# Moving the low-part subtractions of the retention weights to GpSimd, and a normalisation scale from the gate stage into the retention stage

### What does this kernel compute?

```python
h = modulate(rmsnorm(x, norm_mix_g[l]), sh_m, sc_m)
proj = h @ w_in[l]
q, k, v, g_ret, b_cv, c_cv, u_cv, g_a, g_b = jnp.split(proj, split_pts, axis=-1)

q = rope(q.reshape(B, S, H, d), cos, sin)
k = rope(k.reshape(B, S, H, d), cos, sin) * (d ** -0.5)
v = v.reshape(B, S, H, d)
y_ret = head_layernorm(retention_chunkwise(q, k, v, log_gamma)).reshape(B, S, RET_WIDTH)
y_a = (jax.nn.silu(g_ret) * y_ret) @ ret_w_out[l]
...
y_b = (b_cv * conv) @ conv_w_out[l]

merged = jax.nn.sigmoid(g_a) * y_a + jax.nn.sigmoid(g_b) * y_b
x = x + gt_m[:, None, :] * (merged @ mix_w_out[l])
```

### What does the change do?

`low_on_pool` now also names the retention units 308 to 336, so 29 subtractions go from VectorE's queue to GpSimd's; the first three units stay on VectorE. In `retain`, the two reciprocals of a head (`r_factor`) move into the next head's first two score steps and its `r_end` from step 1 to step 2; the credits between pieces are 3.7, 6.4, 5.6 and 3.7 where they were 3.5, 6.0, 5.2, 4.4 and 1.4. `first_norm` goes into heads 0 and 1 and `r_first` into heads 2 and 3, out of the gate stage. The gate's temporaries are `TB[4]` and `TB[5]` in turn, not `TB[5]` and `TB[6]`.

```diff
@@ -48,7 +48,7 @@
 
 
 def low_on_pool(i):
-    return 5 <= i < U_WQ or U_WQ + 4 <= i < U_U
+    return 5 <= i < U_WQ or U_WQ + 4 <= i < U_U or U_RET + 3 <= i < U_RET + 32
 
 
 
@@ -637,18 +637,23 @@
                 if kb:
                     yield ("r_low", h, kb - 1)
                 yield ("r_decay", h, kb)
-                if kb == 1 and h:
+                if kb in (0, 1) and h:
+                    yield ("r_factor", h - 1, kb)
+                if kb == 2 and h:
                     yield ("r_end", h - 1)
-                yield 3.5
+                if h in (2, 3):
+                    yield ("r_first", 4 * (h - 2) + kb)
+                yield 3.7
             yield ("r_low", h, 3)
-            yield 6.0
+            yield 6.4
             yield ("r_values", h)
-            yield 5.2
+            if h < 2:
+                yield ("first_norm", h)
+            yield 5.6
             yield ("r_root", h)
-            yield 4.4
-            yield ("r_factor", h, 0)
-            yield ("r_factor", h, 1)
-            yield 1.4
+            yield 3.7
+        yield ("r_factor", 7, 0)
+        yield ("r_factor", 7, 1)
         yield ("r_end", 7)
 
     yield from project(0)
@@ -677,11 +682,6 @@
         yield ("gate_a", m)
         if m == 2:
             yield ("mod_end", 1)
-        if m < 2:
-            yield ("first_norm", m)
-        elif m < 6:
-            yield ("r_first", 2 * m - 4)
-            yield ("r_first", 2 * m - 3)
         if m == 7:
             yield from group(u + 1)
             yield ("gate_b", m)
@@ -2252,7 +2252,7 @@
                 tt(MG[:, m, :], P[4 * (m % 2) + 1][:, :], TB[2 + m % 2][:, :], ALU.mult).then_inc(s_ma, 1)
 
             def merge_b(m):
-                g = TB[5 + m % 2]
+                g = TB[4 + m % 2]
                 v.wait_ge(s_used, U_GATE + 4 * m + 4)
                 v.wait_ge(s_gb, m + 1)
                 tt(g[:, :], P[4 * (m % 2) + 3][:, :], g[:, :], ALU.mult).then_inc(s_mb, 1)
@@ -2649,7 +2649,7 @@
                 c.wait_ge(s_used, U_GATE + 4 * m + (2 if m == 7 else 3))
                 if m >= 2:
                     c.wait_ge(s_mg, m - 1)
-                e.activation(TB[5 + m % 2][:, :], P[4 * (m % 2) + 2][:, :], ACT.Sigmoid).then_inc(s_gb, 1)
+                e.activation(TB[4 + m % 2][:, :], P[4 * (m % 2) + 2][:, :], ACT.Sigmoid).then_inc(s_gb, 1)
 
             def merged(m):
                 c.wait_ge(s_mg, m + 1)
```

### What does the profiler show before the change?

How to read it: one execution, slowest core, us unless ns; L and a number is a source line. 1 busy time by engine, 2 the same in 40 slices (tenths; PEclk the granted TensorE clock), 3 DMA queues, 4 the chain that set the end, 5 groups by cost and what they waited for, 6 DMA issues and landing times.

```text
span 2531.0 us, 35040 instructions
## 1 busy us (share of the span) xinstructions
PE 2474.6 (98%) x13577; PEld 2236.6 (88%) x13593; DVE 1825.4 (72%) x3334; ACT 1064.8 (42%) x1585; POOL 483.3 (19%) x344
## 2 busy tenths in 40 slices
PE   8999899999999999999999999999999999999998
PEld 6788888899999998999999999787788888888887
DVE  7876577999999989688888887787786335533323
ACT  6555366345555555333333335444422223422222
POOL 3222165033322353233333310000000000000000
PEclk9999999999999999999999999999999999999999
DMA  4211344588988899999999983222275333233231
GB/s 167 68 60 43 117 142 160 182 305 329 331 302 301 309 398 365 362 377 365 367 368 364 363 315 128 75 84 96 93 265 188 100 100 108 75 100 98 89 105 42
DMA packets 191236, 519.12 MB, mean 205 GB/s; under 512 B 15896, under 2 KB 67096, under 8 KB 187872
## 3 DMA queue, kind: packets, MB, share of 16 engines
q1 hardware_dynamic: 154208, 382.66, 43.2%
q0 software_dynamic: 36864, 134.23, 14.6%
HBM read 464.34 MB, written 52.49 MB: 204 GB/s over the span
## 4 chain that ended last, share of the span: by engine, by line
PE 81%; DVE 11%; DMA 4%; ACT 3%; issue 2%; SPq 0%; DVEq 0%; ACTq 0%
PE P L1240 25%; PE P L1242 25%; PE P L1241 24%; DMA GB<-un,SI 3%; DVE wl L1696 2%; PE P L1584 1%; PE P L1247 1%; DVE GB L2000 1%; ACT wh L2326 1%; DVE T L1696 1%; DVE D L1696 1%; DVE RQ L2211 0%; DVE RW L1696 0%; DVE RU L1696 0%; DVE OE L1696 0%
## 5 line engine op out<-in xcount | busy, mean ns | idle before, releaser
L1240 PE MATMUL P<-XH,wh 128*128 128x512 f32 (+2 forms) x2272 | 851.1, 375 | 9.4 <-DVE wl L1696 6.7
L1242 PE MATMUL P<-XH,wl 128*128 128x512 f32 (+2 forms) x2272 | 824.8, 363 | 0.0
L1241 PE MATMUL P<-XL,wh 128*128 128x512 f32 (+2 forms) x2272 | 824.2, 363 | 0.0
L1696 DVE TENSOR_TENSOR wl<-raw,wh 128x1024 fp32r<-128x1024 f32 x418 | 506.4, 1219 | 39.5 <-ACT wh L2326 39.5
L2326 ACT ACTIVATE wh<-raw 128x1024 fp32r<-128x1024 f32 x458 | 480.7, 1052 | 127.2 <-PE P L1242 125.7
L1240 PEld LDWEIGHTS P<-XH,wh 128*128 128x128 f32 x2272 | 429.3, 189 | 56.4 <-DVE wl L1696 10.3
L1242 PEld LDWEIGHTS P<-XH,wl 128*128 128x128 f32 x2272 | 428.2, 188 | 48.0
L1241 PEld LDWEIGHTS P<-XL,wh 128*128 128x128 f32 x2272 | 429.2, 189 | 42.5 <-issue 1.9
L1240 PE MATMUL P<-AH,wh 128*128 128x384 f32 x1024 | 343.7, 336 | 2.2 <-DVE wl L1696 1.7
L1242 PE MATMUL P<-AH,wl 128*128 128x384 f32 x1024 | 342.2, 334 | 0.0
L1241 PE MATMUL P<-AL,wh 128*128 128x384 f32 x1024 | 342.2, 334 | 0.0
(11 more groups left out here) (326 smaller groups left out, 3211.1 us busy)
## 6 DMA issues: line engine op xcount, KB each, us to landing
raw<-wts SPq DMA_DIRECT2D x211, 512.0 KB, 3.6
raw<-ut SPq DMA_DIRECT2D x128, 512.0 KB, 6.6
raw<-vt SPq DMA_DIRECT2D x128, 512.0 KB, 9.7
hdram<-HID SPq DMA_DIRECT2D x64, 384.0 KB, 4.7
gdram<-GS SPq DMA_DIRECT2D x24, 1024.0 KB, 6.3
GI<-gdram SPq DMA_DIRECT2D x16, 1536.0 KB, 13.1
HI<-hdram SPq DMA_DIRECT2D x32, 768.0 KB, 11.8
AWC<-adat SPq DMA_DIRECT2D x64, 256.0 KB, 5.4
```

What stands on the lines that cost most here:

```text
L1240: e.matmul(bank, wh[:, w], H, start=start, stop=False)
L1241: e.matmul(bank, wh[:, w], L, start=False, stop=False)
L1242: return e.matmul(bank, wl[:, w], H, start=False, stop=stop)
L1696: return e.tensor_tensor(dst, a, b, op)
```

### How long did it take before?

| what | value |
|---|---|
| device time, median of 3 runs | 2532.75 us (2530.61 to 2533.06) |
| profiled execution, its own time | 2532.75 us |
| its span in the profile | 2531.0 us |
| TensorE matmul busy in the span | 2474.6 us (98%) |
| VectorE, ScalarE, GpSimd busy | 1825.4 us (72%), 1064.8 us (42%), 483.3 us (19%) |
| granted TensorE clock, mean | 0.994 of full speed |
| one low part on VectorE (L1696) | 1219 ns, 418 of them |
| one low part on GpSimd (L2695) | 2431 ns, 40 of them |
| one 128 x 256 reciprocal on VectorE (L2211, in the retention stage) | 1724 ns |

### What happened to the run time?

The edit cost 0.88% of the run time.

| what | before | after |
|---|---|---|
| device time, median | 2532.9 us (4 runs, 2530.61 to 2536.27) | 2556.22 us (4 runs, 2551.56 to 2557.02) |
| ratio of after to before, 95% interval | | 1.0088, 1.0074 to 1.0102 |
| span of the profiled execution | 2531.0 us | 2550.2 us |
| VectorE busy | 1825.4 us | 1820.0 us |
| GpSimd busy | 483.3 us | 553.9 us |

A forecast was written before the change was run, and what follows sets the result against it. TensorE was taken to bound the program, so VectorE relief counts only where TensorE waits: 2.5 (first head's idle) + 2.5 (clock) + 1.2 (squares) = 6.2 us, giving 2526.5 us, between 2524.0 and 2530.5.

The forecast's parts named there:

- its parts should come in time: Retention stage: idle GpSimd needs 2.43 us for a part where TensorE takes over 5 us for a unit.
- The first head's idle: TensorE's wait for the rotated k: rotation starts some 2.5 us sooner, idle shrinks from 4.29 to about 1.8 us.
- The clock: Behind the first head's idle: granted clock stays at 1.00 instead of 0.51 for 5.2 us, about 2.5 us back.
- the waits for the squares: Four TensorE waits (1.5 us) behind a VectorE queue the subtractions lengthen; shorter queue and new credits bring 1.2 us.
- The moved scale operations: Ten on VectorE, with the 29 subtractions some 45 us of work, nearly all running beside matmuls.
- emptying the gate stage: Gate stage: brings 0, since TensorE does not wait there.
- The rival: GpSimd's parts beside busy VectorE slow both: 0.3 us more wait at each of eight heads, about 2535 us; slower: 0.06.

### Why was the prediction wrong?

**The main cause.** The change made the kernel 23.3 us slower (ratio 1.0088, 1.0074 to 1.0102) because the 29 low-part subtractions, once on GpSimd, hold up VectorE; the new order on VectorE adds 9.2 us to it. While GpSimd runs a subtraction, which reads SBUF, a VectorE instruction with both inputs in SBUF stands still until it has ended: the subtraction of a 128x512 score block took 2.46 us where it took 0.69 before, and ended 0.54 us behind GpSimd's; one of 128x128 took 1.90 us where it took 0.29, and ended 0.15 us behind. A head's 128x128 subtraction is the last link ahead of the product of scores and values, so TensorE, which never waited there before, waited 11.8 us in seven places. The longest of these waits, 2.45 us each, came where the order of the change had put a scaling of the first block's norm ahead of that subtraction: the scaling, also with two SBUF inputs, was held up for 2.75 us, where it takes 0.65. With GpSimd writing zeros in place of the subtractions (so that the low part is left out of the result), and all else as in the change, the kernel took 2528.63 us: the reads cost 27.6 us. With VectorE's order left as it was before they cost 22.3 us (2547.0 us with the subtractions moved alone, 2524.74 with zeros written).

The Trainium skill, SBUF — State Buffer, section "Who interferes with whom", says that a VectorE instruction with two SBUF inputs contends with a GpSimd instruction that reads SBUF, not with one that only writes. The same page of the Trainium skill, section "SBUF: two separate sides", adds that whichever starts first has the shared ports for its whole instruction, and the other is blocked. The traces agree with both, with VectorE's ends 0.54 and 0.15 us behind GpSimd's and no stretched score subtraction (0.694 us at most) beside pure writes. It also works the other way: a GpSimd subtraction that began at 1668.60 us, 0.04 us after the start of a VectorE instruction with two SBUF inputs that ran until 1669.21, took 2.87 us where 2.39 was usual.

**GpSimd does nothing in this stage, so its parts should come in time.** They did: TensorE waited for one only once, 0.8 us. But the question was not whether the parts would come in time; it was what GpSimd would take from VectorE.

**The first head's idle was to shrink from 4.29 to about 1.8 us, worth 2.5 us.** The two subtractions did leave VectorE's queue, and the rotation began 2 us earlier. Its last two steps have both inputs in SBUF; beside GpSimd's three parts they took 1.20 and 2.06 us in place of 0.69 each, and the first scores started at the old time (1605.08 against 1605.22 us). With zeros written and VectorE's order as before they took 0.69 us again, and the idle was 1.56 us.

**The clock was then to stay up, worth 2.5 us more.** It fell: the granted clock was 0.61 over 4.4 us behind the first head's waits of 0.8 and 2.3 us, and it fell again behind the waits of 1.17 and 2.45 us in the third head (0.72 over 6 us) and of 1.18 and 2.45 us in the fourth, where 14 matmuls started in 6 us at half clock. These two are new losses. Where the idle was indeed short (0.65 and 0.91 us, with zeros written) the clock stayed at 1.00, as forecast.

**The new credits were to take back 1.2 us of the waits for the squares.** The reverse. The subtractions did lengthen the queue ahead of the squares: with them off VectorE, zeros written and the order as before, no such wait was left. With only the reciprocals' new place and the credits, these waits went from 1.5 us in four heads to 5.4 us in six, and the kernel took 2536.99 us, 3.8 more. The reciprocals (1.74 us each) had stood where VectorE was waiting anyway, for ScalarE's roots; in the next head's score steps they come ahead of the next rotation, for whose result ScalarE's queue waits before it gets to the squares. That last link is read from the order of the queues and was not tried by itself.

**The moved scale operations were to run beside matmuls, and emptying the gate stage was to bring 0.** The second half was right: the gate stage is as long as before (162.5 us from the first to the last matmul on the retention's output, in both). The first was not: with the low parts left on VectorE and all else as in the change the kernel took 2542.8 us, 9.8 more than before, of which 6.0 come with the scalings, as TensorE then waits 3.4 us for the scores' low parts, all of it in the two heads that hold the eight scalings of the residual.

**The rival and its price.** The prediction did name the way it went, that GpSimd's parts beside a busy VectorE slow both, but priced it at 0.3 us in each of eight heads, 2.4 us in all, and gave it a chance of 0.06. The step that failed is this term: the sum put it at nothing and the rival at 2.4 us, where the reads cost 22.3 us with the order as before. The forecast took 1.22 and 2.43 us, the mean lengths of a low part on either engine, and nothing in its sum was a VectorE instruction beside a running subtraction on GpSimd. Rows of the kernel before, from the end of the attention stage, where GpSimd also subtracts, would have given the price. The timeline of VectorE:

```profile
289.74 4.70 DVE L1696 TENSOR_TENSOR wlr<-raw,whr 128x1024 fp32r<-128x1024 f32 x2 [2.00 <-ACT whr L2326]
...
296.63 1.21 DVE L1696 TENSOR_TENSOR wlr<-raw,whr 128x1024 fp32r<-128x1024 f32 x1
```

and GpSimd's beside it:

```profile
287.31 2.70 POOL L2695 TENSOR_TENSOR wl<-raw,wh 128x1024 fp32r<-128x1024 f32 x1 [0.17 <-POOL wl L2695]
290.18 3.18 POOL L2695 TENSOR_TENSOR wl<-raw,wh 128x1024 fp32r<-128x1024 f32 x1 [0.17 <-POOL wl L2695]
```

Two subtractions with both inputs in SBUF took 4.70 us beside GpSimd, and a third, alone, 1.21.

**The sum, put right.** Taking VectorE's subtractions away is worth 8.4 us (2524.74 against 2533.17 us, with zeros written and the order as before), where the forecast had 6.2: that part of its mechanism holds, at the first head, for the clock and for the squares. The reads of the subtractions cost 22.3 us, and the new order on top of them 9.2 us (2556.22 less 2547.0). -8.4 + 22.3 + 9.2 = 23.1 us, against 23.3 measured. The three terms are steps from one kernel to the next, so that they add up is no check of the causes. And the order's price hangs on what GpSimd does: 9.2 us beside its subtractions, 9.8 with the low parts on VectorE, but 3.9 with zeros written (2528.63 less 2524.74).

### What carries over to other kernels?

GpSimd is not a free second VectorE: before moving an elementwise instruction there, list what VectorE runs meanwhile with both inputs in SBUF, and count each as able to lose the whole GpSimd instruction (here 2.4 us for work of 0.3 to 0.7 us). Look for that in single rows of an existing trace, not in means. And a slow instruction that sits where its engine waits anyway is in a good place; moved between the steps of a chain that another engine needs, it can cost that engine time (here 3.8 us for the sixteen reciprocals and the new credits).

### What did the runs show of the hardware beyond that?

A VectorE tensor_scalar on four elements per partition, with one input in SBUF, is also held up, and by pure writes too. Normally 0.17 us, it took 1.61 us in the kernel after (it ended at 1607.27 us, GpSimd's third part at 1607.24) and 0.67 us beside GpSimd's writes of zeros (it ended at 1599.72 us, the write at 1599.69). So GpSimd's writes do not leave every VectorE instruction free; they left those with two SBUF inputs free. The Trainium skill, SBUF — State Buffer, section "Who interferes with whom", counts tensor_scalar among the instructions that can take both port pairs, when their operands meet its conditions, and so contend with GpSimd; these two rows agree.
